# Attention inside an encoder layer, three steps deep instead of two: scores of s, transposes of s-2, values of s-3

### Which function is being tuned?

```python
# differential attention (4 heads, two maps each, chunk-causal)
p1 = softmax(where(mask, q1b @ k1.T * scale, -inf))
p2 = softmax(where(mask, q2b @ k2.T * scale, -inf))
out = (p1 - lam * p2) @ v
...
# sliding window of 128 frames, with a sink logit per head (4 heads)
m = maximum(sc.max(-1), snk); e = exp(sc - m)
out = (e / (e.sum(-1) + exp(snk - m))) @ v
...
# forgetting attention (4 heads, causal)
out = softmax(where(causal, q @ k.T * scale + cum_q - cum_k, -inf)) @ v
```

### What does the change do?

In round s the scores of s come first, then the transposes of s-2, then the values of s-3, and there is one round more. VectorE takes the maxima of s ahead of normalising s-1. The first maps have four slots of 1024 columns instead of two; the second maps of the differential steps move to the two halves of the norm buffer `gb`. ScalarE's waits follow: for the transposes of s-4 instead of s-2 before a first map, for the normalising of s-2 before a second map, and for the residual that used the norm buffer.

```diff
-    for s in range(len(steps) + 2):
+    for s in range(len(steps) + 3):
         if s in at:
             plan.append(at[s])
-        if s >= 2:
-            plan.append(("turn", s - 2))
         if s < len(steps):
             plan.append(("scores", s))
-        if s >= 2:
-            plan.append(("values", s - 2))
+        if 2 <= s < len(steps) + 2:
+            plan.append(("turn", s - 2))
+        if s >= 3:
+            plan.append(("values", s - 3))
...
-        probs = probs_flat.rearrange("p (n m s) -> p n m s", n=2, m=2)
+        probs = [probs_flat.rearrange("p (n s) -> p n s", n=4), gb.rearrange("p (n s) -> p n s", n=2)]
+        PROBS_SLOTS = (4, 2)
...
-                                    probs[:, s % 2, 0, P * (4 * n + b):P * (4 * n + b) + P])
+                                    probs[0][:, s % 4, P * (4 * n + b):P * (4 * n + b) + P])
...
-                if s >= 2:
-                    act.wait_ge(pt_full, chunk_of[s - 1])
+                if s >= 4:
+                    act.wait_ge(pt_full, chunk_of[s - 3])
+                if kind == "diff":
+                    act.wait_ge(res_ready, NT)
                 for m in range(2 if kind == "diff" else 1):
                     item = item_of[("s", s, m)]
+                    if m and s >= 2:
+                        act.wait_ge(probs_ready, s - 1)
                     act.wait_ge(row_max, RMS_OF[(s, m)] + 1)
...
-                    nc.scalar.activation(probs[:, s % 2, m, 0:n], wide[item % 2][:, 0:n], ACT.Exp, bias=bias,
+                    nc.scalar.activation(probs[m][:, s % PROBS_SLOTS[m], 0:n], wide[item % 2][:, 0:n], ACT.Exp, bias=bias,
                                          accum_out=sums[:, s % 2, m:m + 1]).then_inc(wide_read, 1)
...
-                p = probs[:, s % 2]
+                p, p2 = probs[0][:, s % 4, 0:n], probs[1][:, s % 2, 0:n]
...
                 if kind == "scores":
                     if what == FOX_LOG_AT:
                         fox_log()
+                    maxima(what)
                     if what:
                         normalise(what - 1)
-                    maxima(what)
```

More of the change, by code:

```diff
@@ L1675, in normalise @@
                     link(nc.vector.tensor_tensor(r[:, 2:3], r[:, 1:2], neg_lam, ALU.mult))
-                    link(nc.vector.tensor_scalar(p[:, 1, 0:n], p[:, 1, 0:n], r[:, 2:3], None, ALU.mult))
-                    nc.vector.scalar_tensor_tensor(p[:, 0, 0:n], p[:, 0, 0:n], r[:, 0:1], p[:, 1, 0:n],
+                    link(nc.vector.tensor_scalar(p2, p2, r[:, 2:3], None, ALU.mult))
+                    nc.vector.scalar_tensor_tensor(p, p, r[:, 0:1], p2,
                                                    ALU.mult, ALU.add).then_inc(probs_ready, 1)
@@ L1684, in normalise @@
                 link(nc.vector.reciprocal(r[:, 0:1], total))
-                nc.vector.tensor_scalar(p[:, 0, 0:n], p[:, 0, 0:n], r[:, 0:1], None, ALU.mult).then_inc(probs_ready, 1)
+                nc.vector.tensor_scalar(p, p, r[:, 0:1], None, ALU.mult).then_inc(probs_ready, 1)
             def augment(group):
```

### What did one profiled run look like?

The page is one execution under the profiler, slowest core; times in us unless marked ns, Lnnn a source line. Parts: engine busy times, 40 slices in busy tenths (PEclk is TensorE's granted clock), DMA queues, the critical chain, the costliest instruction groups (busy, mean ns, idle before and its releaser), DMA issues.

```text
span 2051.9 us, 27752 instructions
## 1 busy us (share of the span) xinstructions
PE 1903.6 (93%) x8296; PEld 1259.2 (61%) x8297; DVE 1109.4 (54%) x1905; ACT 820.2 (40%) x1396; POOL 457.3 (22%) x395
## 2 busy tenths in 40 slices
PE   6999989997998999998998989999999999999991
PEld 3464647564564447886574446777776777777771
DVE  4794525234353215104331747777777777777764
ACT  3014323233354011215302125656665666666654
POOL 4600000101001221000003302333333343334330
PEclk9999999999999999999999999999999999999996
DMA  5310000000024003303202258989999999999975
GB/s 187 103 41 21 1 21 21 1 1 1 1 103 164 31 31 103 103 1 109 82 1 99 104 222 297 342 305 333 312 352 319 353 313 352 315 320 330 322 216 199
DMA packets 100731, 334.91 MB, mean 163 GB/s; under 512 B 20519, under 2 KB 50331, under 8 KB 75712
## 3 DMA queue, kind: packets, MB, share of 16 engines
q1 hardware_dynamic: 76592, 278.20, 36.1%
q0 software_dynamic: 21888, 51.58, 10.4%
q10 hardware_dynamic: 2192, 4.32, 0.5%
HBM read 301.38 MB, written 60.82 MB: 177 GB/s over the span
## 4 chain that ended last, share of the span: by engine, by line
PE 62%; DMA 23%; DVE 5%; ACT 5%; issue 4%; POOLq 0%; SPq 0%; POOL 0%; DVEq 0%; ACTq 0%
DMA acc<-arena,idx_out 22%; PE psum L832 14%; PE psum L1174 7%; PE psum L986 5%; PE psum L1194 4%; PE psum L1033 4%; PE psum L888 4%; PE psum L861 3%; PE psum L1084 3%; PE psum L920 3%; PE psum L805 3%; PE psum L1022 3%; PE psum L1063 2%; PE psum L1077 1%; PE psum L1161 1%
## 5 line engine op out<-in xcount | busy, mean ns | idle before, releaser
L1961 DVE TENSOR_TENSOR gu_lo<-gu_w,gu_hi 128x1024 fp32r<-128x1024 f32 x296 | 343.0, 1220 | 147.2 <-ACT gu_hi L1507 147.2
L1507 ACT CAST gu_hi<-gu_w 128x1024 fp32r<-128x1024 f32 x296 | 288.9, 1059 | 7.5 <-issue 7.5
L832 PE MATMUL psum<-arena 128*128 128x512 f32 (+1 forms) x640 | 281.7, 600 | 8.3 <-issue 3.2
L1194 PE MATMUL psum<-arena 128*128 128x512 f32 x592 | 273.7, 605 | 1.2 <-ACT arena L1534 1.2
L1174 PE MATMUL psum<-gu_hi,xgT_hi 128*128 128x512 f32 x592 | 237.7, 401 | 1.1 <-DVE xgT_lo L1951 1.1
L1174 PE MATMUL psum<-gu_hi,xgT_lo 128*128 128x512 f32 x592 | 231.7, 391 | 0.0
L1174 PE MATMUL psum<-gu_lo,xgT_hi 128*128 128x512 f32 x592 | 231.2, 391 | 0.0
L777 POOL DMA_INDIRECT acc<-arena,idx_out x74 | 131.1, 1772 | 395.3 <-DMA acc<-arena,idx_out 345.5
L832 PEld LDWEIGHTS psum<-arena 128*128 128x128 f32 (+1 forms) x640 | 119.9, 189 | 160.8 <-issue 158.3
L1541 ACT COPY arena<-psum 128x1024 f32<-128x1024 f32 x74 | 75.1, 1015 | 267.6 <-PE psum L1194 172.3
L1657 DVE TENSOR_REDUCE negm<-psum 128x1 f32<-128x256 f32 (+7 forms) x128 | 84.1, 672 | 176.6 <-PE psum L892 176.5
(11 more groups left out here) (270 smaller groups left out, 2832.3 us busy)
## 6 DMA issues: line engine op xcount, KB each, us to landing
gu_w<-in_exp_wg SPq DMA_DIRECT2D x65, 1024.0 KB, 8.2
gu_w<-in_exp_wu SPq DMA_DIRECT2D x65, 1024.0 KB, 8.7
arena<-in_exp_wd SPq DMA_DIRECT2D x65, 1024.0 KB, 9.5
h_res<-arena SPq DMA_DIRECT2D x16, 512.0 KB, 2.6
arena<-h_res SPq DMA_DIRECT2D x16, 512.0 KB, 7.4
arena<-in_xkv SPq DMA_DIRECT2D x8, 1024.0 KB, 7.6
arena<-in_w_in SPq DMA_DIRECT2D x12, 512.0 KB, 6.8
arena<-in_x SPq DMA_DIRECT2D x8, 512.0 KB, 7.2
```

Of the source, the lines that this page charges most:

```text
L832: mm = nc.tensor.matmul(dst[0:m, HALF * half:HALF * half + HALF], w[:, k, c0:c0 + m], hT[:, k, HALF * half:HALF * half + HALF], start=(k = ...
L1194: mm = nc.tensor.matmul(wide[1][:, HALF * c:HALF * c + HALF], hT_exp[:, b, k, :], wd_w[b][:, k, HALF * c:HALF * c + HALF], start=(k == 0), ...
L1507: nc.scalar.copy(gu_hi[b][:, q // 2, U * (q % 2):U * (q % 2) + U], gu_w[b][:, q // 2, U * (q % 2):U * (q % 2) + U]).then_inc(gu_rounded, 1)
L1961: nc.vector.tensor_tensor(gu_lo[b][:, q // 2, cols_q], gu_w[b][:, q // 2, cols_q], gu_hi[b][:, q // 2, cols_q].bitcast(F32), ALU.subtract) ...
```

### How fast was the old version?

| | us |
|---|---|
| median of 3 runs | 2053.92 |
| lowest, highest | 2050.52, 2056.32 |
| the profiled execution's own time | 2053.66 |
| its span in the trace | 2051.9 |
| TensorE matmuls busy | 1903.6 (93%) |
| VectorE busy | 1109.4 (54%) |
| ScalarE busy | 820.2 (40%) |
| first and last start of a row maximum (L1657) | 170.9, 621.1 |

### Faster or slower?

Change in run time: -0.62%.

| | before | after |
|---|---|---|
| median, us | 2056.26 (6 runs) | 2042.88 (6 runs) |
| lowest, highest, us | 2050.52, 2059.43 | 2039.47, 2047.25 |
| span in the trace, us | 2051.9 | 2041.5 |
| mean granted TensorE clock of that execution | 0.977 | 0.974 |
| last row maximum starts, us | 621.1 | 604.3 |

The ratio is 0.9938, with a 95% interval of 0.9921 to 0.9956: the kernel became 13 us faster. In the pair of traces attention ends 15.3 us earlier, and 10.4 us of it are left at the end of the span.

What follows compares the result with a forecast made beforehand. The prediction took TensorE to bound the kernel in attention. Waits of 22.3 + 4.3 = 26.6 us go, less 5 us for VectorE, 1 us to drain and 3 us for short steps: about -18 us, 2036 us, range 2027 to 2049.

Steps and rivals of the forecast that it cites:

- The main cause: Sliding-window steps: the loop maximum, exponential, sum, normalising, next maximum takes 2.15 us a step, and the change cuts it.
- TensorE's waits for the copy of the transposed probabilities: Before the values matmuls in attention: 22.3 us of TensorE waiting for ScalarE's copy would go.
- The rival, slower end: TensorE stalls on the two score banks in all 96 steps, 0.2 us each: +19 us, 2073 us; chance of slower 0.03.
- the transposes' waits: Before the transposes in attention: 4.3 us of TensorE waiting for VectorE's normalising would go.
- gave back 5 us: 32 sliding-window steps: VectorE becomes nearly as tight as TensorE, an estimated 0.15 us lost in each, 5 us.
- 3 us for short steps: Start of each head pair: the two score banks still bind in short steps, 3 us given back.
- no instruction's work changes: Attention: instructions keep their work; only some waits are added on ScalarE, which isn't the bound; no size given.
- The 1 us for draining the longer pipeline: The attention pipeline gets one more step to drain, about 1 us given back.
- The gain should reach the end: Stages behind attention start when it ends, so the gain of about 18 us should reach the kernel's end.

### Why was the prediction right in its range, and which terms were wrong?

The prediction was 2036 us, 18 us less, with a range of 2027 to 2049; measured were 2042.88 us, 13.4 us less by the medians, so it promised 4 to 5 us too much.

**The main cause.** The prediction said that a loop sets the pace of the short steps (maximum, exponential, normalising, next maximum) because VectorE normalises step s-1 before it takes the maxima of step s, and that the change cuts it. That is shown. Sliding-window steps of two key tiles went from 2.15 us to between 1.43 and 1.90 us (1.62 us in the mean of five in a row), and TensorE's waits for the copy of the transposed probabilities, ahead of the matmuls with the values, from 22.3 to 2.1 us. The parts have to act together. With the deeper order but VectorE normalising first, the step stayed at 2.14 us, those waits at 12.6 us, the scores' waits for the exponential rose from 3.0 to 6.7 us, and the kernel took 2046.6 us (0.9968). In the kernel before with the maxima taken first and nothing else changed, it took 2111.8 us (1.0279), with 74.6 us of the transposes waiting for the normalising. With all of the change but the transposes left ahead of the scores it took 2118.1 us (1.0304), with 84.4 us of such waits. Those two close another loop: scores, maxima, normalising, transposes, scores. So the order of scores and transposes on TensorE and that of maxima and normalising on VectorE must change together. Not shown is what the third step of depth adds: no run had the scores and the maxima first and still the values of s-2.

**The rival, slower end.** The prediction's strongest way to be slower was that scores ahead of the transposes would stall on the two score banks. They hardly do: the scores' idle time went from 6.8 to 8.8 us. Their waits for the exponential to free a bank fell from 3.0 to 2.3 us; what rose, from 3.6 to 6.3 us, were waits for ScalarE's copies of the projections that use the same banks. The large stall lies on the other side, when the scores are not ahead.

**The term that failed: the transposes' waits.** The prediction let 4.3 us of the transposes' waits for the normalising go. They stayed at 4.2 us. About half is one wait of 2.2 us behind VectorE's copying of the forget-gate rows, which the change doesn't touch, and 1.0 us is the third of the memsets below. And 4.8 us came in new, in two places. At the end of each of the two differential head pairs GpSimd zeroes 4096 columns for 3.51 us, released by the last scores. Before, the multiply that met it came late in it and took 1.20 us (0.75 us alone). With the maxima first, the multiply of a 1024-column step starts 1.5 us behind the start of the memset and took 2.56 us, and TensorE, with only short scores to make, waited 2.25 and 2.58 us. Before and after, the multiply ended 0.54 to 0.55 us after the memset. With the memsets released two steps later the multiply took 0.75 us and these waits fell to 1.2 us. The Trainium skill (SBUF — State Buffer, "Who interferes with whom") describes a port pair shared by VectorE and GpSimd as an exclusive lock: when a VectorE instruction runs in a mode that uses both ports, which `tensor_scalar` can enter, whoever issues first has the pair for the whole instruction and the other "fully blocks". The trace agrees: the multiply didn't get slower in proportion but ended with the memset, and a multiply of 128 columns (0.29 us alone) took 3.03 us when it met the memset near its start. The page also excepts an instruction with two SBUF inputs against one of GpSimd that only writes; in the trace the two-input operation behind the multiply kept its 1.28 us beside the next memset.

**Two terms whose size was luck.** The prediction gave back 5 us because VectorE would be nearly as tight as TensorE, and 3 us for short steps where the two score banks bind. Neither happened: in the long run of sliding-window steps VectorE waits 0.24 to 0.42 us for the scores each time, and the waits on the exponential fell. Amounts near these were lost elsewhere. The prediction said that no instruction's work changes, but the matmul behind a values matmul pays for its weight load, and as that is now a score, scores are busy 6.5 us more and transposes 2.8 us less, 3.7 us net. The scores' waits for the copied projections took 2.7 us more. On the other side the projections' own waits for the exponential fell from 3.4 to 0.3 us, which the sum didn't count. The 1 us for draining the longer pipeline was not measured apart.

**"The gain should reach the end" held in part.** In the traces 15.3 us at the end of attention became 10.4 us at the end of the span. The clock has two levels, 1.2 and 2.4 GHz, and a matmul of 128x512 that takes 0.592 us at the higher takes up to 1.19 us at the lower. So I count half of the time at the lower level, the span times (1 - mean granted clock), as lost to it: 2051.9 x (1 - 0.97736) = 46.5 us before, 2041.5 x (1 - 0.97425) = 52.6 us after. That is a little too much for both, since 17.4 and 18.4 us of it lie behind the last matmuls, where the lower clock costs nothing. Between the end of attention and there it is 16.8 us before and 23.4 us after, 6.6 us more, while 4.9 us of the gain went missing. Before was a lucky execution, though. Over all runs that list a clock the mean loss is 51.7 and 48.3 us before (11 and 9 runs, on two chips) and 53.1 and 51.3 us after (6 and 6 runs), so on average the change pays 1 to 3 us for the clock. The means of span times clock fell from 2001.0 and 2003.2 us to 1988.3 and 1988.5 us: 13 to 15 us by the work and its waits, 14.7 us in the pair on one chip. In the same terms the deeper order with VectorE normalising first won 2.3 us by work and 4.3 us by clock. That the slips after attention are the clock's rests on these sums; no run held the clock fixed.

### What carries over to other kernels?

When engines in order pass work round in a pipeline, write down every loop through their orders, not only the wait that shows: here the visible wait was for a copy, its cause was a maximum queued behind a normalising, and moving that alone cost 57 us. Change the orders that belong to one loop together. Then look at what newly coincides on VectorE and GpSimd, and put memsets beside long TensorE work.

### What did the runs show of the hardware?

- A GpSimd memset holds some of VectorE's SBUF-to-SBUF multiplies until about its end. Beside one of 3.51 us, 0.75 us became 2.56 us (1024 columns) and 0.29 us became 3.03 us (128 columns); beside one of 1.81 us, 0.35 us became 1.05 us (256 columns). Maxima read from PSUM beside the same memset kept their time (1.23 us).
- Releasing three memsets two steps later made the kernel 13.4 us faster, with idle time at the transposes down by only 4.7 us. The mean granted clock rose from 0.9748 (6 runs) to 0.9800 (4 runs), with every run of the one below every run of the other. By span times (1 - clock), 51.3 us lost became 40.5 us, 10.8 us of the 12.7 us between the mean spans; span times clock went from 1988.5 to 1986.6 us. One place shows a wait and the lower clock together: with the 2.25 us wait for the held multiply the granted clock from 233 to 237 us is 0.57 and the eight transposes behind the wait take 1.97 us, and with the memset later it is 1.00 and they take 1.09 us. Why the clock then stays at 2.4 GHz more of the time after attention wasn't tried and stays open.
- Between runs of one kernel the clock explains most of the spread: the changed kernel ran between 2039.5 us (0.975) and 2047.3 us (0.972), while span times clock stayed within 1986.8 to 1990.0 us, of which up to 2 us is the rounding of the clock to three digits.
